# Modulation sums on VectorE, conv reciprocals spread later, expert weights in 8 KB runs

### Which function is being tuned?

```python
ada = silu(c) @ w_ada + b_ada                       # (1, 1024) @ (1024, 6144)
sh1, sc1, g1, sh2, sc2, g2 = split(ada, 6)
h = modulate(rms_norm(x, norm1_g), sh1, sc1)        # h*(1+scale)+shift
b_gate, c_gate, hc, u, v = split(h @ w_in)          # (1024, 2560)
y_conv = b_gate * causal_conv3(c_gate * hc)         # 512 wide
y_sp = gelu(u) * (W_s @ rms_norm(gelu(v)) + b_s)    # 8 heads, blocks of 128 tokens
y = rms_norm per head of 64 (concat(y_conv, y_sp))
x = x + g1 * (y @ w_out)                            # (1024, 1024)
h2 = modulate(rms_norm(x, norm2_g), sh2, sc2)
combine = grouped top-2 router(h2)                  # 16 experts in 4 groups
for e in range(16):
    out += combine[:, e] * ((silu(h2 @ w_gate[e]) * (h2 @ w_up[e])) @ w_down[e])   # 1024 -> 512 -> 1024
return rms_norm(x + g2 * out, final_g)
```

### What does the change do?

The second and third modulation thirds are no longer multiplied on TensorE. VectorE scales each unit by silu(c)'s column (one value for each partition) and adds it to the sum so far, in the ring's slots; the last slot then holds the sum over the eight units, and four matmuls with a block of ones add it up over the 128 partitions, for both thirds ahead of chunk 4. The units' places in the ring's order change to match, and the slots' release too. The reciprocals of the conv half are spread after the first quarter of chunk 5, which now waits for the first four blocks of y only; the second half of chunk 5 waits for the rest. The expert weights are loaded so that a partition takes consecutive rows of the weight matrix, in one run of 8 KB, where before it took rows 128 apart in runs of 2 KB or 4 KB; the transposes of tokens and activations read every eighth (or fourth) column to match.

```diff
--- before.py
+++ after.py
@@ -56,8 +56,9 @@
     SLOTS = 8
 
     CHUNK_COLS = [4, 3, 1, 2, 0]
-    ada_units = {0: 0, 1: 16, 2: 26}
-    chunk_units = [8, 10, 12, 14, 24, 34, 36]
+
+    ada_units = [list(range(8)), [12, 13, 14, 15, 16, 19, 20, 21], [22, 23, 26, 27, 28, 29, 30, 31]]
+    chunk_units = [8, 10, 17, 24, 32, 34, 36]
     W_OUT_HALF = [1, 0]
     FIRST_MOE_UNIT = 38
     FIRST_MOE_PIECE = 28
@@ -186,7 +187,7 @@
     C_COL, N1_COL, N2_COL, MIX_COL, CW_COL, CB_COL, SPB_COL, ADA_COL, NV = 0, 8, 16, 24, 32, 44, 48, 56, 72
     ss1, r1, ssv, rv = st[:, 0:4], st[:, 4:8], st[:, 8:12], st[:, 12:16]
     ssp, rsp = st[:, 16:48], st[:, 48:80]
-    ss2, r2, epsc = st[:, 80:84], st[:, 84:88], st[:, 88:89]
+    ss2, r2, epsc, one_col = st[:, 80:84], st[:, 84:88], st[:, 88:89], st[:, 89:90]
 
     with ExitStack() as ctx:
         bank = ctx.enter_context(nc.psum_tensor("bank", [P, 8, BANK], F32))
@@ -206,6 +207,7 @@
         vec_in, ws_in, spg_in, n2_in, rw_in, rb_in, fin_in = map(sem, (
             "vectors_in", "w_s_in", "sp_gain_in", "norm2_row_in", "router_w_in", "router_b_in", "final_gain_in"))
         ada_b_in = [sem(f"ada_bias_in{q}") for q in range(3)]
+        s_adaacc, s_onescol = sem("ada_unit_added"), sem("ones_columns_ready")
         hi_ready, lo_pool, lo_dve, piece_used, ada_used = map(sem, (
             "hi_ready", "lo_by_pool", "lo_by_dve", "piece_used", "ada_unit_used"))
         step, pool_step = sem("dve_step"), sem("pool_step")
@@ -277,11 +279,12 @@
         y_rows_dram = y_dram.rearrange("(e r) d -> e r d", r=P)
 
         def rows_of(w, e):
-            return w[0, e].rearrange("(k p) n -> p k n", p=P)
+
+            return w[0, e].rearrange("(p k) n -> p k n", p=P)
 
         def ada_third(u):
 
-            return next((q for q in range(3) if ada_units[q] <= u < ada_units[q] + K), None)
+            return next((q for q in range(3) if u in ada_units[q]), None)
 
         def chunk_unit(p):
 
@@ -347,8 +350,12 @@
             def freed(u):
 
                 q = ada_third(u)
-                if q is not None:
-                    sp.wait_ge(ada_used, 8 * q + u - ada_units[q] + 1)
+                if q == 0:
+                    sp.wait_ge(ada_used, ada_units[0].index(u) + 1)
+                elif q is not None and u != ada_units[q][-1]:
+                    sp.wait_ge(s_adaacc, 8 * (q - 1) + ada_units[q].index(u) + 2)
+                elif q is not None:
+                    sp.wait_ge(ada_used, 8 + q)
                 elif u < FIRST_MOE_UNIT:
                     first = next(n for n in range(7) if chunk_units[n] <= u < chunk_units[n] + 2)
                     sp.wait_ge(piece_used, 4 * first + 2 * (u - chunk_units[first]) + 2)
@@ -377,7 +384,7 @@
                     freed(u - RING)
                 q = ada_third(u)
                 if q is not None:
-                    k = u - ada_units[q]
+                    k = ada_units[q].index(u)
                     sp.dma_start(ring[:, u % RING, :], w_ada[0, k * P:(k + 1) * P, q * UNIT:(q + 1) * UNIT])\
                         .then_inc(landed[u % RING], 16)
                 else:
@@ -644,7 +651,7 @@
             for p in range(22, 24):
                 high1(p)
 
-            act_e.wait_ge(s_adaq, 10)
+            act_e.wait_ge(s_adaq, 4)
             for n, src in enumerate((ada1, ada2)):
                 act_e.dma_start(rows_dram[n], src[0:P:32, :]).then_inc(s_rows_out, 16)
             for p in range(24, 26):
@@ -758,6 +765,7 @@
 
             v.memset(epsc, EPS).then_inc(s_eps, 1)
 
+            v.memset(one_col, 1.0).then_inc(s_onescol, 1)
             link(v.memset(head_ones4[:], 0.0))
             for j in range(4):
                 v.memset(head_ones4[0:64, 32 * j:32 * j + 1], 1.0).then_inc(s_ho, 1)
@@ -804,10 +812,29 @@
                     link(v.tensor_copy(hT_hi[:, k, :], bank[:, k, :]))
                 v.tensor_tensor(hT_lo[:, k, :], bank[:, k, :], hT_hi[:, k, :].bitcast(F32), ALU.subtract).then_inc(s_hT, 1)
 
+            def add_unit(n):
+
+                q, k = 1 + n // K, n % K
+                u = ada_units[q][k]
+                dve.wait_ge(landed[u % RING], 16 * (u // RING + 1))
+                unit = ring[:, u % RING, :]
+                if k == 0:
+                    ins = v.tensor_scalar(unit, unit, vcols[:, k:k + 1], None, ALU.mult)
+                else:
+                    dve.wait_ge(s_adaacc, n)
+                    ins = v.scalar_tensor_tensor(out=unit, in0=unit, scalar=vcols[:, k:k + 1],
+                                                 in1=ring[:, ada_units[q][k - 1] % RING, :], op0=ALU.mult, op1=ALU.add)
+                ins.then_inc(s_adaacc, 1)
+
+            dve.wait_ge(s_silu_c, 1)
+            for n in range(4):
+                add_unit(n)
             for t in range(T):
                 dve.wait_ge(s_gelu, t + 1)
                 v.tensor_tensor_reduce(bank[:, t, :], v_tok[:, t, :], v_tok[:, t, :], 1.0, 0.0, ALU.mult, ALU.add,
                                        ssv[:, t:t + 1]).then_inc(s_vsq, 1)
+            for n in range(4, 9):
+                add_unit(n)
             dve.wait_ge(s_vstd, 1)
             link(v.reciprocal(rv, ssv))
             dve.wait_ge(spg_in, 16)
@@ -815,6 +842,8 @@
                 v.scalar_tensor_tensor(out=v_tok[:, t, :], in0=v_tok[:, t, :], scalar=rv[:, t:t + 1], in1=spg_b[:],
                                        op0=ALU.mult, op1=ALU.mult).then_inc(s_vn, 1)
 
+            for n in range(9, 14):
+                add_unit(n)
             dve.wait_ge(s_gelu, 2 * T)
             for h in range(H):
                 dve.wait_ge(s_mixed, h // 2 + 1)
@@ -833,11 +862,18 @@
                 v.tensor_tensor(y_h, y_h, rsp[:, t * H:(t + 1) * H].rearrange("p (h o) -> p h o", o=1).broadcast_to([P, H, HD]),
                                 ALU.mult).then_inc(s_spn, 1)
 
-            dve.wait_ge(ada_b_in[1], 64)
-            dve.wait_ge(ada_used, 16)
-            for j in range(4):
+            for n in range(14, 16):
+                add_unit(n)
+            for q, rows in ((2, ada2), (1, ada1)):
+                dve.wait_ge(ada_b_in[q], 64)
+                dve.wait_ge(ada_used, 8 + q)
+                v.tensor_tensor(rows[:], rows[:], bank[:, 8 - q, :], ALU.add).then_inc(s_adaq, 1)
+            dve.wait_ge(n2_in, 32)
+            dve.wait_ge(s_adaq, 2)
+            for j in range(2):
                 r = slice(32 * j, 32 * j + 1)
-                v.tensor_tensor(ada1[r, :], ada1[r, :], bank[r, 7, :], ALU.add).then_inc(s_adaq, 1)
+                v.scalar_tensor_tensor(out=ada2[r, :], in0=ada2[r, :], scalar=1.0, in1=n2_row[r, :],
+                                       op0=ALU.add, op1=ALU.mult).then_inc(s_adaq, 1)
 
             for t in range(CT):
                 dve.wait_ge(s_c, t + 1)
@@ -861,18 +897,6 @@
                                        in1=hT_hi[:, 4 + m, :].bitcast(F32), op0=ALU.mult, op1=ALU.subtract).then_inc(s_yT, 1)
             dve.wait_ge(s_nstd, 1)
             v.reciprocal(conv_r[:], conv_std[:]).then_inc(s_rc, 1)
-
-            dve.wait_ge(ada_b_in[2], 64)
-            dve.wait_ge(n2_in, 32)
-            dve.wait_ge(ada_used, 24)
-            for j in range(4):
-                r = slice(32 * j, 32 * j + 1)
-                v.tensor_tensor(ada2[r, :], ada2[r, :], bank[r, 5, :], ALU.add).then_inc(s_adaq, 1)
-            dve.wait_ge(s_adaq, 8)
-            for j in range(2):
-                r = slice(32 * j, 32 * j + 1)
-                v.scalar_tensor_tensor(out=ada2[r, :], in0=ada2[r, :], scalar=1.0, in1=n2_row[r, :],
-                                       op0=ALU.add, op1=ALU.mult).then_inc(s_adaq, 1)
 
             for t in range(CT):
                 dve.wait_ge(s_exp, t + 1)
@@ -1233,17 +1257,25 @@
             pe.wait_ge(s_hones, 1)
             nc.tensor.transpose(bank[:, 3, 0:P], head_ones4[:], ident[:]).then_inc(s_expT, 1)
 
-            def ada(q, b, between=None):
+            def ada(b, between):
 
                 for k in range(K):
-                    u = ada_units[q] + k
+                    u = ada_units[0][k]
                     pe.wait_ge(landed[u % RING], 16 * (u // RING + 1))
                     for j in range(4):
                         m = mm(bank[32 * j:32 * j + 1, b, :], vcols[:, k:k + 1], ring[:, u % RING, j * BANK:(j + 1) * BANK],
                                start=(k == 0), stop=(k == K - 1))
                     m.then_inc(ada_used, 1)
-                    if between:
-                        between(k)
+                    between(k)
+
+            def ada_sum(q, b):
+
+                slot = ada_units[q][-1] % RING
+                pe.wait_ge(s_adaacc, 8 * q)
+                for j in range(4):
+                    m = mm(bank[32 * j:32 * j + 32, b, :], one_col.broadcast_to([P, 32]), ring[:, slot, j * BANK:(j + 1) * BANK],
+                           start=True, stop=True)
+                m.then_inc(ada_used, 1)
 
             def turn_ada(src, b):
 
@@ -1272,7 +1304,7 @@
```

(35 more changed lines are left out.)

### What did one profiled run look like?

The page is one execution under the profiler, slowest core; times in us unless marked ns, Lnnn a source line. Parts: engine busy times, 40 slices in busy tenths (PEclk is TensorE's granted clock), DMA queues, the critical chain, the costliest instruction groups (busy, mean ns, idle before and its releaser), DMA issues.

```text
span 577.3 us, 7088 instructions
## 1 busy us (share of the span) xinstructions
PE 535.2 (93%) x2530; PEld 408.9 (71%) x2531; DVE 405.0 (70%) x450; ACT 302.7 (52%) x376; POOL 124.5 (22%) x89
## 2 busy tenths in 40 slices
PE   1789999999998999878899999999999999999984
PEld 0268888885846788236788888888888888888741
DVE  1142205262669407787899999999999999999737
ACT  3156413140061105604778777788778787787503
POOL 0029523370045302630021110111101111000050
PEclk9999999999998999997999999999999999999999
DMA  8999624227979731315999999999999999997084
GB/s 332 413 387 401 270 74 144 77 73 291 406 268 392 255 141 74 147 50 189 339 350 386 396 400 404 401 394 398 401 402 399 394 401 401 403 397 293 37 298 176
DMA packets 64122, 171.11 MB, mean 296 GB/s; under 512 B 4362, under 2 KB 5458, under 8 KB 61028
## 3 DMA queue, kind: packets, MB, share of 16 engines
q1 hardware_dynamic: 56512, 151.04, 68.6%
q0 software_dynamic: 4032, 14.68, 6.6%
q10 hardware_dynamic: 3556, 5.09, 2.5%
HBM read 158.73 MB, written 12.08 MB: 296 GB/s over the span
## 4 chain that ended last, share of the span: by engine, by line
PE 80%; DVE 11%; DMA 5%; ACT 1%; issue 1%; SPq 1%; POOL 0%; DVEq 0%; POOLq 0%
PE bank L1294 23%; PE bank L1296 23%; PE bank L1295 23%; DMA ring<-in_w_ada 4%; PE bank L1242 3%; PE bank L1433 2%; PE bank L1289 2%; DVE ring_lo L1016 2%; DVE h_tok L909 2%; DMA y_back<-y_dram,row_of 1%; PE bank L1459 1%; DVE hT_lo L883 1%; PE bank L1257 1%; DVE hT_hi L882 1%; PE bank L1340 1%
## 5 line engine op out<-in xcount | busy, mean ns | idle before, releaser
L576 ACT ACTIVATE w_hi<-ring 128x1024 fp32r<-128x1024 f32 x220 | 218.5, 1059 | 33.1 <-PE bank L1296 13.9
L1016 DVE TENSOR_TENSOR ring_lo<-ring,w_hi 128x2048 fp32r<-128x2048 f32 x96 | 215.5, 2287 | 12.6 <-ACT w_hi L576 12.6
L1294 PE MATMUL bank<-w_hi,xT_hi 128*128 128x512 f32 x256 | 102.6, 401 | 3.5 <-DVE xT_lo L1025 3.0
L1296 PE MATMUL bank<-ring_lo,xT_hi 128*128 128x512 f32 x256 | 100.8, 394 | 0.0
L1295 PE MATMUL bank<-w_hi,xT_lo 128*128 128x512 f32 x256 | 100.7, 393 | 0.0
L468 POOL TENSOR_TENSOR ring_lo<-ring,w_hi 128x1024 fp32r<-128x1024 f32 x28 | 68.9, 2486 | 107.3 <-ACT w_hi L576 107.3
L1294 PEld LDWEIGHTS bank<-w_hi,xT_hi 128*128 128x128 f32 x256 | 48.7, 190 | 14.0 <-DVE xT_lo L1025 3.5
L1296 PEld LDWEIGHTS bank<-ring_lo,xT_hi 128*128 128x128 f32 x256 | 48.6, 190 | 10.6
L1295 PEld LDWEIGHTS bank<-w_hi,xT_lo 128*128 128x128 f32 x256 | 48.7, 190 | 9.7
L473 POOL COPY tok_now<-tok_of 128x1 int32 (+1 forms) x16 | 12.8, 804 | 195.7 <-PE bank L1433 180.9
L1294 PE MATMUL bank<-w_hi,hT_hi 128*128 128x512 f32 x128 | 50.8, 397 | 2.0 <-DVE ada L870 1.9
(11 more groups left out here) (218 smaller groups left out, 659.5 us busy)
## 6 DMA issues: line engine op xcount, KB each, us to landing
ring<-in_exp_w_gate SPq DMA_DIRECT2D x32, 1024.0 KB, 11.1
ring<-in_exp_w_up SPq DMA_DIRECT2D x32, 1024.0 KB, 12.0
ring<-in_exp_w_down SPq DMA_DIRECT2D x32, 1024.0 KB, 11.9
ring<-in_w_ada SPq DMA_DIRECT2D x24, 1024.0 KB, 13.6
ring<-in_w_in SPq DMA_DIRECT2D x10, 1024.0 KB, 15.2
y_dram<-y_rows SPq DMA_DIRECT2D x15, 512.0 KB, 12.9
ring<-in_w_out SPq DMA_DIRECT2D x4, 1024.0 KB, 14.2
xs<-in_x ACTq DMA_DIRECT2D x4, 512.0 KB, 7.2
```

The lines of the kernel that those rows point to most:

```text
L576: nc.scalar.activation(w_hi[:, p % SLOTS, :], raw_of(p), ACT.Copy).then_inc(hi_ready, 1)
L1016: v.tensor_tensor(ring_lo[u][:], ring[:, u, :], w_hi[:, p % SLOTS:p % SLOTS + 2, :].bitcast(F32) .rearrange("p a n -> p (a n)"), ALU.subtr ...
L1294: mm(out_ap, a_hi, b_hi, start=first, stop=False)
L1296: return mm(out_ap, a_hi, b_lo, start=False, stop=last)
```

### What were the times without the change?

| | |
|---|---|
| time, median of 3 runs | 578.67 us (578.27 to 579.81) |
| the profiled execution: time, span | 579.1 us, 577.3 us |
| TensorE matmul busy | 535.2 us (93%) |
| VectorE busy | 405.0 us (70%) |
| ScalarE busy | 302.7 us (52%) |
| GpSimd busy | 124.5 us (22%) |
| GpSimd low part of a piece, 128x1024 | 28 times, 2486 ns each |
| VectorE low part of a unit, 128x2048 | 96 times, 2287 ns each |
| moved by DMA | 171.11 MB, mean 296 GB/s |

### What was predicted before the run?

TensorE was taken to bound the kernel ahead of the routing, where the change acts. Terms of 4.9 + 5.5 + 0.6 = 11.0 us took 578.7 to 567.7 us, range 562.0 to 574.0.

### Did it help?

The edit saved 1.7% of the run time.

The changed kernel takes 569.05 us (median of 4 runs, 568.0 to 569.6) against 578.82 us for the kernel before (4 runs): ratio 0.9834, 95% interval 0.9805 to 0.9862, 9.8 us faster. Timed once more on another chip, it took 569.86 us against 578.40 us, ratio 0.9872 (0.9817 to 0.9927).

The account below looks back on a forecast made before the run.

Parts of the forecast that it names:

- The middle sum: Ahead of chunk 4: TensorE's 6.98 us middle modulation sum gives way to both sums together, charged 2.1 us; 4.9 us removed.
- VectorE's sixteen scaled additions for nothing: Ahead of the routing: additions moved to VectorE at about 2.29 us each, some 36 us, charged nothing because VectorE idles.
- The start of chunk 5: Output projection can start near 168.8 instead of 174.36, after GpSimd's split of its first piece: 5.5 us less.
- The stretch from the start of chunk 5 to the end of the projection: Output projection's later part: loses a 1.5 us wait and some reduced clock, against conv splitting beside GpSimd; net gain 0.6 us.
- part of the reduced clock would go: Later part of the output projection: some of the reduced clock is lost, within the net 0.6 us gain.
- two conv blocks to be split within one quarter: Output projection: first two conv blocks scaled and split within 5.4 us beside GpSimd, counted against the net 0.6 us gain.
- The expert stage: TensorE busy 120.00 of 120 us, so the 8 KB runs buy nothing and the earlier start is kept whole.
- The strongest way to slower: 192 expert transposes' strided loads at half speed: 27 us more, 594.6 us; chance of slower overall 0.08.

### Why was the prediction right, and where a term was off?

The main cause: the change takes TensorE's own modulation matmuls out of the projection stage, where TensorE set the pace, and gives them to VectorE, which had the time. By the traces that is worth 5.1 us ahead of chunk 4 (the last of the input projection) and, together with the later spreading of the conv reciprocals, 5.4 us ahead of chunk 5 (the first of the output projection). The kernel went from 578.82 to 569.05 us (ratio 0.9834, 0.9805 to 0.9862); forecast were 567.7 us, a gain of 11.0 us for the measured 9.8. In microseconds that interval is a gain of 8.0 to 11.3, so the times themselves leave the forecast gain open; what was off is read from the traces.

**The middle sum: forecast 4.9 us less ahead of chunk 4, measured 5.1.** The second third of the modulation row, multiplied on TensorE ahead of chunk 4, stood in the chain of waits with 6.98 us; now the second and last third together, as two groups of four matmuls, take 1.85 us, where 2.1 had been charged from a like row. With 5.15 us of filler matmuls put in that place, the start of chunk 4, that of chunk 5 and the end of the projection came 5.17, 5.14 and 4.97 us later, and the time was 5.4 us longer (575.23 against 569.86 us on the same chip, with ratios to the kernel before of 0.9951, 0.9916 to 0.9986, and 0.9872, 0.9817 to 0.9927; it is the milestones of the traces that are clear, the times alone are not).

**VectorE's sixteen scaled additions for nothing: right in the sum, low in size.** They replace TensorE's matmuls. Forecast were some 36 us of added VectorE work; it was 46 us (fourteen of 3.1 us mean and two of 1.3). With the additions cut to 32 of 2048 columns, which left VectorE 17 us of them, chunk 5 began at the same 121.89 us after chunk 0 as with them (121.88). Not much was left, though. These rows are the last two additions of the changed kernel, TensorE's matmuls that need them, and VectorE's next instruction, which waited for those:

```profile
125.55 4.79 DVE L825 SCALAR_TENSOR_TENSOR ring<-ring,vcols 128x2048 f32<-128x2048 f32 x2
...
132.21 1.92 PE L1276 MATMUL bank<-ring,st 128*32 128x512 f32 x16
...
134.27 1.28 DVE L870 TENSOR_TENSOR ada<-ada,bank 128x512 f32<-128x512 f32 x2 [3.92 <-PE bank L1276]
```

The additions end at 130.34 us, and TensorE takes them up at 132.2, when chunk 3 has ended: 1.9 us of slack.

**The start of chunk 5: forecast 5.5 us sooner, measured 5.4.** Before, the last sum stood here, and VectorE's bias additions behind it:

```profile
164.44 6.91 PE bank L1242 x64
171.48 0.68 DVE ada L870
```

With both it was 9.9 us from the end of the head sums (the sums of squares of the conv half, 164.45 us) to the first matmul of chunk 5 (174.36). Now it is 4.5 us: 9.9 - 4.5 is the 5.4 us. The reading was that with the last sum, its bias additions and the spreading out of the way, GpSimd's low part of the first piece of weights would be the last to come (a piece is split by ScalarE and then GpSimd before TensorE can use it). The trace shows that it was: ScalarE's copies at 159.71 us, the low part from 160.86 for 2.36 us, the first matmul at 163.35. The 6.9 us of removed matmuls are not the measure of this term: 4.5 us of fillers in the wait that is left cost nothing, and spreading the reciprocals early again cost 2.0 us by the trace, because TensorE then waited for VectorE's reciprocal instead (572.67 us, ratio 0.9900, 0.9868 to 0.9932). What is left of the 5.4 us is the last sum and its bias additions, which no run takes apart.

**The stretch from the start of chunk 5 to the end of the projection: forecast 0.6 us won, measured 0.2 us lost** (44.14 us before, 44.36 us after). This is the term that was mis-sized, as far as one pair of executions shows. The forecast said that part of the reduced clock would go. It grew. The first quarter of chunk 5 takes 5.7 us at full clock. It took 7.20 us before (174.36 to 181.56 us), at a granted clock of 0.75 over most of it, and 7.85 us after, at 0.71, behind a wait of 4.5 us: 0.65 us more. In three more profiled executions with that wait left in, it took 8.2 to 8.5 us. The spreading, now inside the chunk, took 1.07 us more, and the wait of 1.50 us for VectorE's conv blocks went: 0.65 + 1.07 - 1.50 is the 0.2 us. What the forecast charged for, two conv blocks to be split within one quarter beside GpSimd, cost nothing: a cast was stretched, to 2.13 us for 0.43, but the second block was done at 177.76 us and TensorE took up the third quarter at 177.82.

With the wait filled with matmuls, the full clock came back in the first quarter, but the time stayed (569.89 us): VectorE's conv blocks came 1.8 us too late and the clock fell a quarter later. So two limits lie behind one another here, and the low clock alone does not explain what was lost. The same can be seen without the change. With only the expert loads and their transposes changed, the first quarter ran at full clock, in 5.6 us. TensorE then waited 3.10 us for VectorE's conv blocks, the clock fell to 0.58 behind that wait, and the stretch took 46.80 us for 44.14. Against that execution the changed kernel's 44.36 us are 2.4 us won. So the sign of this term hangs on where the clock falls in the one execution that is profiled, and how large it is in the mean stays open.

**The expert stage: forecast nothing for the 8 KB runs, measured nothing.** With nothing but the runs and their strided transposes put into the kernel before, it took 578.75 against 578.26 us (ratio 1.0003, 0.9989 to 1.0018), with landings of 8.3 to 9.1 us for 11.1 to 12.0. TensorE was busy 120.00 of 120 us either way. The Trainium skill, in the specifications of "DMA: Bandwidth & Descriptors", puts the smallest transfer for full rate at 512 bytes; this case agrees as far as its runs of 2 KB and 8 KB go, 393 and 404 GB/s in such a stretch with no one waiting.

**The strongest way to slower, strided weight loads:** had the expert transposes' loads taken twice as long and stood in the open, that would have been 27 us. They do load slower, 188 ns for 140 on the tokens and 210 for 138 on the activations, but they hide behind matmuls: the token transposes themselves go from 272 to 273 ns, those of the activations from 272 to 283. These 11 ns, 64 times, are 0.7 us at the most, which the interval of the kernel with the runs and these loads alone (0.9989 to 1.0018) can't show.

What remains between the 10.3 us won by the end of the projection and the 9.8 us at the end is 0.3 us up to the first token transposes, in the wait for the gathered tokens (3.02 us for 2.69), and 0.2 us after. That is less than runs of one kernel differ by (568.0 to 569.6 us), and its cause stays open.

### What carries over to other kernels?

Work moved off the engine that bounds a stage is worth what it occupied in the chain of waits, one for one, if the receiving engine ends it in time: find the instruction that needs the result and compare ends (here 130.3 against 132.3 us), at durations measured with the neighbour engine busy. Where the moved work stood in front of a wait, ask which engine is next in line; that one, and not the duration of the work, sets the gain. And a wait of some 4.5 us that is left on TensorE is paid a second time in clock, in the matmuls behind it: here 7.85 to 8.50 us for a quarter of 5.7. Before filling it, look for the next wait: here the filled wait only brought TensorE sooner to one for VectorE, and saved nothing.

### What did the runs show of the hardware?

VectorE was slowed about two to more than five times beside GpSimd, and GpSimd 1.4 times beside VectorE, depending on VectorE's instruction and where its operands lay. While GpSimd worked through its low parts (nine in 32.04 us, 3.56 us each, for 2.49 us in the mean of before), VectorE's squares with both inputs in SBUF took 2.89 us:

```profile
48.49 13.11 DVE L825 SCALAR_TENSOR_TENSOR ring<-ring,vcols 128x2048 f32<-128x2048 f32 x3
61.52 2.89 DVE L834 CUSTOM_DVE_ANT_0 bank<-v_tok 128x512 f32<-128x512 f32 x1
```

```profile
60.58 0.70 DVE L809 CUSTOM_DVE_ANT_0 bank<-v_tok 128x512 f32<-128x512 f32 x1 [12.93 <-ACT v_tok L601]
```

The second fence is the kernel before, where GpSimd had ended its low parts at 59.75 us and stood still until 65.65: 0.70 us. The additions took 4.4 us beside GpSimd and 2.35 alone. The cast of a conv block (one input, in SBUF) took 2.40 us beside GpSimd and 0.43 alone. A scaling with one input in PSUM took 0.74 to 0.75 us with GpSimd at work as well as without. The Trainium skill, in "SBUF — State Buffer", under "Who interferes with whom", says that a VectorE instruction with two SBUF inputs, or in a two-port mode, and a GpSimd instruction that reads SBUF hold a shared pair of ports one after the other, each for its whole length. The rows agree: the subtraction with two SBUF inputs that takes 0.69 us alone takes 2.77 us beside a GpSimd instruction of 2.4 us.

The stretches of low clock do not stand in the same place in every execution of the same TensorE code. Behind the same wait of 1.91 us, the first quarter of chunk 5 took 7.20 us in an execution of the kernel before and 5.6 us in one with only the expert loads and transposes changed. Behind the transposes in chunk 5 it was the other way: the first ran at full clock, and the second at 0.58 for 6.8 us; the first expert matmuls then took 0.24 us in the second and 0.43 us in the first. Single milestones of two profiles can thus differ by 2 to 3 us with equal times; two profiles of the changed kernel agreed within 0.4 us at the same milestones.
